# Hybrid encoder layer on eight cores: folded step-size transposes, later cumulative sums, a reordered head-pair loop, and low parts written over the raw weights

## Chip, cores and metric

One Trainium2 chip. The kernel runs on all 8 of its cores; each computes its own 256 of the 2048 tokens (1024 of the prompt, 1024 of the sample) and reads what else it needs of its sequence. The metric is device time in microseconds of the slowest core; lower is better.

## Reference

One encoder layer in fp32. The token mixer has one input projection, whose columns go to 8 heads of neighbourhood attention and to 16 heads of a bidirectional state-space scan; both outputs are concatenated and projected. The channel mixer is a gated MLP with a width-3 convolution on the gate.

```
h = rms_norm(x, norm_mix_pre);  proj = h @ w_in          # q, k, v, z, xbc, dt_raw
att = neighbourhood_attention(rms(q), rms(k), v, rpb)     # 8 heads, windows of 8 x 16 tokens
xbc = silu(depthwise_conv(xbc, conv_w, conv_b))           # 5 taps; x, B, C
dt  = softplus(dt_raw + dt_bias);  a = -exp(a_log)
y   = ssd_scan(x, dt, a, B, C) + flip(ssd_scan(flip ...)) + x * d_skip
y   = rms_norm(y * silu(z))
x1  = x + rms_norm(concat(att, y) @ w_out, norm_mix_post)
h2  = rms_norm(x1, norm_ffn_pre)
f   = gelu(depthwise_conv(h2 @ w_gate, 3 taps)) * (h2 @ w_up)
out = x1 + rms_norm(f @ w_down, norm_ffn_post)
```

`ssd_scan` works in chunks: cumulative sums of dt * a, their exponentials as decays inside a chunk, states at the chunks' ends that are passed on, and outputs from both.

## The kernel before

**Precision.** Each fp32 product is three fp32r products (`three`, L494 to L496): high by high, high by low, low by high. So each unit of weights (128 x 1024 as a rule) goes through three steps before TensorE may use it. SyncE loads it raw (`load`, L424). ScalarE casts it to its high part (`split_to`, L925). POOL (`lo_of`, L1743) or VectorE (`lo_of`, L1288) subtracts the high part from the raw and writes the low part; `lo_on_vector` says which of the two. Units lie in rings: `FRONT = (3, 2)` has 3 raw slots, 2 high and 2 low ones for the projections, `BACK = (4, 3)` has 4, 3 and 3 for the output projection and the FFN. A load waits for the low part of the unit that had its slot (`lo_made(u - slots)`); a cast and POOL's subtraction wait until TensorE has used the unit that had theirs (`weights_used`).

**Front.** TensorE projects two convolution tiles (B) in three pieces, each with a piece of the step sizes dt (`steps`) and sums of squares, then k and q. `turned_steps` (L539) turns dt into token order: 9 tiles, each as two products with a half of the identity, added in the bank. VectorE scales them (`inverse`, L1303, and L1306, whose third result is `dt_scaled` 3) and works out dt and dt * a up to `da_ready`. The cumulative sums (L563 to L571) go to bank 5, and ScalarE reads them after job `("k", 1, 0)`: copies, an Exp into `cs_exp`, a Ln, then `silu(0)`. VectorE waits for `cs_exp` before it goes on behind `conv(1)`.

**Head pairs.** Eight times (`for j in range(NX)`), TensorE projects x tile X0+j in three pieces, and between the pieces does pair j-1: `turned_x`, `others_states` (L642), `window_states` (L666), `outputs`; then the fills, which are projections of v, k, q and z (`FILLS`). VectorE in pair j runs `scan(j - 1)` (weighted inputs, L1436 and L1444; `scale` of the next tile's first columns, L1313; `entering`, L1459 and L1457; `passed_on`, L1475), then `conv` of the tile's first columns (L1351), `scale` of the last, `masked(j)` (L1504), `conv` of the last, `y_of(j - 1)` (L1491 to L1497) and `masses(j)`. ScalarE does `centre`, `silu` (L1017) and `decays` (L1026), and then issues the transfer of the next pair's sums from memory:

```
                    if 1 <= j < NX - 1:
                        act.wait_ge(S["y_done"], j)
                        rows_of_sums(act, j + 1)
```

POOL makes differences of these rows (L1750, `seg_ready`), between its low parts, in the order of the units. `masked(j)` needs `seg_ready`; `conv` needs `centred`, which needs `scale`.

**Attention, output projection, FFN.** 18 attention units follow, then 16 units `out` with two casts of ScalarE per output tile between its reads (L1224, L1227) and the root of the sums of squares (L910). The FFN has 22 iterations of three units: gate (`gu` 2p), up (`gu` 2p+1), down (p-1). In each, ScalarE casts three units (L925), applies Gelu (L1252) and casts the result (L1258); POOL does the low parts of gate and up (two L1743), VectorE that of down (L1288), the gate's taps (L1703 to L1706), the product (L1708, L1710) and the low part of the result (L1712).

Each engine's order is written out by hand, and TensorE's is `JOBS`. `JOB` gives a job's number; `job_done` and `job_read` count jobs by TensorE and by its readers; `turning(n)` is one of three banks.

## Time and profile before

| what | value |
|---|---|
| runs of the kernel | 706.33 us median of 3 (700.76 to 707.72) |
| the profiled execution | 697.65 us; span 695.9 us (core 2; cores 691.5 to 695.9) |
| granted TensorE clock, mean of a core | 0.944 to 0.952 |
| TensorE matmul, busy | 619.7 us (89%) |
| VectorE, busy | 528.8 us (76%) |
| ScalarE, busy | 324.2 us (47%) |
| POOL, busy | 239.7 us (34%) |
| moved by DMA | 73.76 MB |

The durations below come from the profiled execution, its slowest core. It took 1.2% less than the median of the timed runs, so sums are made against 697.65 and then set beside the median. A matmul's end is modelled, so the starts of neighbours tell its pace. "idle before, releaser" is the time an engine stood before an instruction, and what ended it. PEclk is the granted TensorE clock, where 1.0 is 2.4 GHz.

### The profile page before, as it was taken

Reading aid. Unit: us, or ns where it says so; the run is one execution under the profiler, and the core shown is the slowest. Engines: PE = TensorE matmul, PEld = TensorE weight load, DVE = VectorE, ACT = ScalarE, POOL = GpSimd, SP = SyncE. Lnnn points to the kernel's source line nnn. Section 1 sums busy time; section 2 is a strip of 40 time slices with the busy share of each in tenths; the row PEclk is TensorE's granted clock in tenths of the full one; section 3 lists DMA queues with packets and bytes.
Section 4 is the critical chain, followed back from the end, with each engine's and each line's share of the span. In section 5 each row is a group of like instructions: output and inputs, shape, how many; then the busy total and the mean of one; then the engine's idle time right before and its main releaser. Section 6 shows DMA issues by size and latency. Waiting matters only on the chain.

```text
span 695.9 us, 10434 instructions; the slowest of 8 cores (691.5 to 695.9 us)
## 1 busy us (share of the span) xinstructions
PE 619.7 (89%) x4014; PEld 557.3 (80%) x4014; DVE 528.8 (76%) x842; ACT 324.2 (47%) x584; POOL 239.7 (34%) x134
## 2 busy tenths in 40 slices
PE   3987899899996999998888995797889999999995
PEld 3887789799886999998865454796779999999993
DVE  4795917776978779679766658557888888888885
ACT  5752164434435164365446456455544444444443
POOL 3331213312121214213246434103255555555551
PEclk9996889999998999999899998998999999999998
DMA  8500203201212111111226220564345555555541
GB/s 258 177 28 35 61 3 101 92 31 52 65 49 62 49 52 61 49 52 64 91 70 164 74 71 14 164 199 142 121 123 180 182 182 183 182 182 182 182 152 61
DMA packets 26737, 73.76 MB, mean 106 GB/s; under 512 B 2560, under 2 KB 10560, under 8 KB 26688
## 3 DMA queue, kind: packets, MB, share of 16 engines
q1 hardware_dynamic: 23580, 70.96, 33.3%
q10 hardware_dynamic: 3108, 2.13, 1.1%
q8 instruction: 32, 0.52, 0.3%
q14 instruction: 17, 0.14, 0.1%
HBM read 72.00 MB, written 1.08 MB: 105 GB/s over the span
## 4 chain that ended last, share of the span: by engine, by line
PE 53%; DVE 27%; ACT 8%; issue 7%; POOL 3%; DMA 1%; SPq 0%; ACTq 0%; DVEq 0%; POOLq 0%
PE bank L494 13%; PE bank L496 12%; PE bank L495 12%; DVE working L1351 3%; DVE working L1704 3%; DVE normalised_rounded L1288 3%; ACT normalised_rounded L925 2%; DVE working_rounded L1712 2%; POOL weights_rounded L1743 2%; PE bank L880 1%; PE bank L666 1%; PE bank L881 1%; PE bank L882 1%; DVE working L1705 1%; PE bank L539 1%
## 5 line engine op out<-in xcount | busy, mean ns | idle before, releaser
L494 PE MATMUL bank<-normalised_rounded,weights_rounded 128*128 128x344 f32 (+4 forms) x480 | 163.6, 341 | 28.8 <-POOL weights_rounded L1743 14.4
L495 PE MATMUL bank<-normalised_rounded,weights_rounded 128*128 128x344 f32 (+4 forms) x480 | 158.2, 329 | 0.0
L496 PE MATMUL bank<-normalised_rounded,weights_rounded 128*128 128x344 f32 (+4 forms) x480 | 158.0, 329 | 0.0
L1743 POOL TENSOR_TENSOR normalised_rounded<-normalised,normalised_rounded 128x1024 fp32r<-128x1024 f32 (+1 forms) x45 | 106.6, 2372 | 106.7 <-ACT normalised_rounded L925 106.7
L494 PEld LDWEIGHTS bank<-normalised_rounded,weights_rounded 128*128 128x128 f32 x480 | 96.3, 201 | 35.6 <-issue 28.6
L1743 POOL TENSOR_TENSOR weights_rounded<-weights,weights_rounded 128x1024 fp32r<-128x1024 f32 x26 | 62.8, 2414 | 157.9 <-ACT weights_rounded L925 157.9
L925 ACT CAST normalised_rounded<-normalised 128x1024 fp32r<-128x1024 f32 (+1 forms) x82 | 81.8, 1002 | 38.8 <-PE bank L496 38.0
L495 PEld LDWEIGHTS bank<-normalised_rounded,weights_rounded 128*128 128x128 f32 x480 | 96.4, 201 | 3.3
L494 PE MATMUL bank<-inputs_rounded,normalised_rounded 128*128 128x258 f32 (+1 forms) x336 | 97.1, 289 | 1.6 <-POOL normalised_rounded L1743 1.6
L496 PEld LDWEIGHTS bank<-normalised_rounded,weights_rounded 128*128 128x128 f32 x480 | 95.8, 200 | 3.2
L496 PE MATMUL bank<-inputs_rounded,normalised_rounded 128*128 128x258 f32 (+1 forms) x336 | 94.5, 281 | 0.0
L495 PE MATMUL bank<-inputs_rounded,normalised_rounded 128*128 128x258 f32 (+1 forms) x336 | 94.3, 281 | 0.0
L1351 DVE SCALAR_TENSOR_TENSOR working<-working 128x684 f32<-128x684 f32 (+2 forms) x88 | 88.7, 1010 | 6.3 <-ACT working L955 3.9
L494 PEld LDWEIGHTS bank<-inputs_rounded,normalised_rounded 128*128 128x128 f32 x336 | 63.2, 188 | 6.6 <-POOL normalised_rounded L1743 5.7
L495 PEld LDWEIGHTS bank<-inputs_rounded,normalised_rounded 128*128 128x128 f32 x336 | 63.7, 189 | 0.8
L496 PEld LDWEIGHTS bank<-inputs_rounded,normalised_rounded 128*128 128x128 f32 x336 | 63.4, 189 | 0.0
L1712 DVE TENSOR_TENSOR working_rounded<-working,working_rounded 128x256 fp32r<-128x256 f32 x22 | 49.3, 2239 | 15.9 <-ACT working_rounded L1258 15.9
L1288 DVE TENSOR_TENSOR normalised_rounded<-normalised,normalised_rounded 128x1024 fp32r<-128x1024 f32 (+1 forms) x37 | 45.3, 1224 | 15.4 <-ACT normalised_rounded L925 15.4
L1252 ACT ACTIVATE working<-working 128x256 f32<-128x256 f32 x22 | 9.2, 419 | 81.6 <-DVE working L1706 81.6
L1750 POOL TENSOR_TENSOR working<-working 86x1032 f32<-86x1032 f32 x8 | 16.0, 2004 | 87.5 <-DMA working<-sums_by_head 87.5
L1313 DVE TENSOR_TENSOR working<-working 128x688 f32<-128x688 f32 (+2 forms) x22 | 22.7, 1041 | 22.2 <-ACT working L1007 22.2
L1704 DVE TENSOR_SCALAR working<-working 128x256 f32<-128x256 f32 x22 | 38.7, 1760 | 0.8
(240 smaller groups left out, 1229.9 us busy)
## 6 DMA issues: line engine op xcount, KB each, us to landing
normalised<-w_gu SPq DMA_DIRECT2D x44, 512.0 KB, 4.5
weights<-w_proj SPq DMA_DIRECT2D x32, 512.0 KB, 3.7
normalised<-w_down_rows SPq DMA_DIRECT2D x22, 512.0 KB, 3.9
normalised<-w_out_tiles SPq DMA_DIRECT2D x16, 384.0 KB, 4.0
inputs<-x SPq DMA_DIRECT2D x6, 688.0 KB, 13.0
working<-bias SPq DMA_DIRECT2D x16, 240.0 KB
working<-sums_by_head ACTq DMA_DIRECT2D x6, 346.7 KB
inputs<-x SPq DMA_DIRECT2D x2, 516.0 KB, 5.8
```

The costliest lines, as they stand in the source:

```text
L494: mm(out, hi_w, hi, start=first, stop=False)
L495: mm(out, hi_w, lo, start=False, stop=False)
L496: return mm(out, lo_w, hi, start=False, stop=last)
L925: copy(unit_hi(u), unit_raw(u)).then_inc(S["hi_split"], 1)
L1252: activate(at(GELU + p % 2 * OWN, OWN), at(GACC + p % 2 * OWN, OWN), ACT.Gelu_apprx_tanh).then_inc(S["gelu_done"], 1)
L1288: tt(unit_lo(u), unit_raw(u), unit_hi(u).bitcast(F), ALU.subtract).then_inc(S["lo_vector"], 1)
L1313: tt(raw, raw, at(RSTD + o, wide), ALU.mult).then_inc(S["scaled"], 1)
L1351: m = stt(acc, at(RAW[t % 2] + o + i, wide), col("conv_w", 5 * t + i), acc, ALU.mult, ALU.add)
L1704: chained(ts(acc, normed[:, 0:OWN], col("fconv_w", 3 * p), col("fconv_b", p), ALU.mult, ALU.add))
L1712: tt(at_r(F_LO + p % 2 * OWN, OWN), act_, at_r(F_HI + p % 2 * OWN, OWN).bitcast(F), ALU.subtract).then_inc(S["f_lo"], 1)
L1743: tt(unit_lo(u), unit_raw(u), unit_hi(u).bitcast(F), ALU.subtract).then_inc(S["lo_pool"], 1)
L1750: tt(seg, seg, spread(of_pair(QSJ, j)[0:CH], CH), ALU.subtract).then_inc(S["seg_ready"], 1)
```

## The change

Five things are done.

1. `turned_steps` takes 9 products with a folded identity `FOLD` (both halves added, by VectorE) instead of 18 with halves.
2. The cumulative sums stand behind `project("k", 1, 1)`, and ScalarE's reads of them behind job `("bt", 0, 2)`.
3. In the front VectorE does only `conv(0)`'s first columns ahead of `inverse(2)`; POOL's low part of unit k0 and its cast come earlier.
4. In the head-pair loop `scale` of the first columns stands behind `entering` and `passed_on`, `masked` ahead of both taps, `y_of(j - 1)` ahead of the last taps; ScalarE's `decays` stands ahead of `silu`.
5. The low part is written over the raw weights. The rings become `FRONT = (4, 3)` and `BACK = (5, 5)` of raw and high slots; a load waits for `weights_used(u - slots)`, and POOL's subtraction waits for no use. ScalarE casts one unit further ahead. Which engine makes a unit's low part stays as it was.

```diff
-FRONT, BACK = (3, 2), (4, 3)
+FRONT, BACK = (4, 3), (5, 5)
+ON_POOL = 4
...
         def unit_lo(u, o=0, n=None):
-            back, _, s = ring(u)
-            return at_r((B_LO if back else W_LO) + s * 1024 + o, UNITS[u][2] if n is None else n)
+            back, r, _ = ring(u)
+            return at_r((B_RAW if back else W_RAW) + r * 1024 + o, UNITS[u][2] if n is None else n)
...
                 if u - first >= slots:
-                    sp.wait_ge(*lo_made(u - slots))
+                    sp.wait_ge(*weights_used(u - slots))
...
             def turned_steps():
 
+                pe.wait_ge(S["fold"], 1)
                 pe.wait_ge(S["dt_scaled"], 3)
                 for c in range(TILES):
                     at0 = WIN + c * CH if c < NCH else OTHERS + (c - NCH) * P
-                    for half in range(2):
-                        m = mm(banks[7][:, c * 32:c * 32 + 32], at(DT_T + at0, P)[0:64], ident[0:64, half * 32:half * 32 + 32], start=half == 0, stop=half == 1)
+                    m = mm(banks[7][:, c * 32:c * 32 + 32], at(DT_T + at0, P)[0:64], at(FOLD, 32)[0:64], start=True, stop=True)
                 m.then_inc(S["dt_done"], 1)
...
-            project("k", 1, 0)
+            for p in range(2):
+                project("k", 1, p)
...
-            project("k", 1, 1)
             turned_b(0)
...
                 if job == ("conv", 0, 1):
                     squares(2)
                     squares(3)
+                    split_to(UNIT["k", 0] + 1)
...
                 if job == ("conv", 1, 2):
-                    split_to(UNIT["k", 0] + 1)
                     read_steps(2)
...
                 if job == ("k", 1, 0):
+                    silu(0)
+                if job == ("bt", 0, 2):
+                    split_to(UNIT["conv", 2] + 1)
                     act.wait_ge(S["cs_done"], 1)
                     copy(at(CSR, 96), banks[5][:, 0:96]).then_inc(S["cs_copied"], 1)
                     copy(at(RK, 9)[0:CHUNK_KEYS], banks[5][0:CHUNK_KEYS, 480:489])
                     activate(at(EX, 480), banks[5][:, 0:480], ACT.Exp).then_inc(S["cs_exp"], 1)
                     act.wait_ge(S["dt_floor"], 1)
                     activate(at(U_, 96), at(U_, 96), ACT.Ln).then_inc(S["dt_log"], 1)
-                    silu(0)
-                if job == ("bt", 0, 2):
-                    split_to(UNIT["conv", 2] + 1)
                     silu(1)
...
+                    decays(j)
                     silu(X0 + j)
-                    decays(j)
...
                 if (kind, i) in UNIT and job not in JOBS[:5]:
-                    split_to(min(UNIT[kind, i] + 2, U_BACK))
+                    split_to(min(UNIT[kind, i] + 3, U_BACK))
...
             for p in range(FK):
-                if p:
-                    split_to(UNIT["down", p - 1] + 1)
                 if p + 1 < FK:
                     split_to(UNIT["gu", 2 * p + 2] + 1)
...
+                split_to(UNIT["down", p] + 1)
...
+            dve.wait_ge(S["const_in"], 16)
+            tt(at(FOLD, 32)[0:64], ident[0:64, 0:32], ident[0:64, 32:64], ALU.add).then_inc(S["fold"], 1)
...
-            for t in B_TILES:
-                conv(t, last=False)
+            conv(0, last=False)
             inverse(2)
...
             conv(0)
+            conv(1, last=False)
             conv(1)
...
-                else:
-                    scale(X0 + j + 1, last=False)
                 entering(j)
                 passed_on(j)
...
             for j in range(NX):
                 if j:
                     scan(j - 1)
-                else:
-                    scale(X0, last=False)
+                scale(X0 + j, last=False)
+                masked(j)
                 conv(X0 + j, last=False)
                 scale(X0 + j)
-                masked(j)
-                conv(X0 + j)
                 if j == NX - 1:
                     lo_of(UNIT["z", 2])
                 if j:
                     y_of(j - 1)
+                conv(X0 + j)
...
             def lo_of(u):
 
                 pool.wait_ge(S["hi_split"], u + 1)
-                back, _, _ = ring(u)
-                slots = (BACK if back else FRONT)[1]
-                if u - (U_BACK if back else 0) >= slots:
-                    pool.wait_ge(*weights_used(u - slots))
```

**TensorE behind the last q and k products of the front.** L563 to L567 are the cumulative sums and L571 the column sums of keys; the rows with 128x512 are `project("k", 1, 1)`. Before:

```order
L496 MATMUL bank<-normalised_rounded,weights_rounded 128x272
L563 MATMUL bank<-working 128x48 [waits da_ready]
L564 MATMUL bank<-working 128x48
L565 MATMUL bank<-working 128x48
L566 MATMUL bank<-working 128x96
L567 MATMUL bank<-working 128x96
...
L571 MATMUL bank<-working 120x1 [waits vt_rstd]
L571 MATMUL bank<-working 120x1 x8
L494 MATMUL bank<-normalised_rounded,weights_rounded 128x512 [waits lo_pool,job_read]
L495 MATMUL bank<-normalised_rounded,weights_rounded 128x512
```

After, where L496 to L498 are the three products, L566 to L574 the sums, and L586 is `turned_b(0)`:

```order
L498 MATMUL bank<-normalised_rounded,weights_rounded 128x272
L496 MATMUL bank<-normalised_rounded,weights_rounded 128x512 [waits lo_pool,job_read]
L497 MATMUL bank<-normalised_rounded,weights_rounded 128x512
...
L498 MATMUL bank<-normalised_rounded,weights_rounded 128x512
L566 MATMUL bank<-working 128x48 [waits da_ready]
L567 MATMUL bank<-working 128x48
...
L574 MATMUL bank<-working 120x1 [waits vt_rstd]
L574 MATMUL bank<-working 120x1 x8
L586 MATMUL bank<-working 86x128 [waits job_read,silu_done]
```

The sums and their wait for `da_ready` moved behind the 24 products of k1's second piece.

**VectorE in head pair 2.** The names: L1444/L1447 the weighted inputs, L1313/L1314 `scale`, L1459/L1462 and L1475/L1478 `entering` and `passed_on`, L1351/L1354 the taps, L1504/L1507 `masked`, L1491/L1494 the start of `y_of`. Before (rows of the same kind left out):

```order
L1444 TENSOR_TENSOR working<-working 86x256
L1313 TENSOR_TENSOR working<-working 128x688 [waits job_read]
L1459 TENSOR_SCALAR working<-bank,working 128x128 [waits pst_done]
...
L1475 SCALAR_TENSOR_TENSOR working<-working,bank 128x64 [waits dve_step]
L1475 SCALAR_TENSOR_TENSOR working<-working,bank 128x64 x3
L1351 SCALAR_TENSOR_TENSOR working<-working 128x684 [waits centred]
L1351 SCALAR_TENSOR_TENSOR working<-working 128x684 [waits dve_step] x3
L1313 TENSOR_TENSOR working<-working 128x344 [waits job_read]
L1504 TENSOR_TENSOR working<-working 86x516 [waits seg_ready]
...
L1351 SCALAR_TENSOR_TENSOR working<-working 128x344 [waits centred]
L1351 SCALAR_TENSOR_TENSOR working<-working 128x344 [waits dve_step] x3
L1491 TENSOR_TENSOR working<-bank,working 86x3x64 [waits y_done]
```

After:

```order
L1447 TENSOR_TENSOR working<-working 86x256
L1462 TENSOR_SCALAR working<-bank,working 128x128 [waits pst_done]
...
L1478 SCALAR_TENSOR_TENSOR working<-working,bank 128x64 [waits dve_step]
L1478 SCALAR_TENSOR_TENSOR working<-working,bank 128x64 x3
L1314 TENSOR_TENSOR working<-working 128x688 [waits job_read]
L1507 TENSOR_TENSOR working<-working 86x516 [waits seg_ready]
...
L1354 SCALAR_TENSOR_TENSOR working<-working 128x684 [waits centred]
L1354 SCALAR_TENSOR_TENSOR working<-working 128x684 [waits dve_step] x3
L1314 TENSOR_TENSOR working<-working 128x344 [waits job_read]
L1494 TENSOR_TENSOR working<-bank,working 86x3x64 [waits y_done]
...
L1354 SCALAR_TENSOR_TENSOR working<-working 128x344 [waits centred]
L1354 SCALAR_TENSOR_TENSOR working<-working 128x344 [waits dve_step] x3
```

`scale` went behind `passed_on`, `masked` with its wait for `seg_ready` ahead of the first taps, and `y_of` with its wait for `y_done` ahead of the last taps (128x344).

**ScalarE at the end of the output projection.** L1224 and L1227 (L1226 and L1229) read an output tile, L910 (L912) is the root, and w_in10 to w_in14 are the semaphores of the raw slots. Before:

```order
L925 CAST normalised_rounded_50<-normalised_49 128x1024 [waits job_done,w_in10]
L1224 COPY inputs_51<-bank1 128x258
L1227 ACTIVATE working_55<-bank1 128x258
L925 CAST normalised_rounded_50<-normalised_49 128x1024 [waits out_squared,weights_used,w_in11]
L1224 COPY inputs_51<-bank2 128x258 [waits job_done]
L1227 ACTIVATE working_55<-bank2 128x258
L910 ACTIVATE working_55<-bank3,working_55 128x258 [waits out_squared,out_sum]
L925 CAST normalised_rounded_50<-normalised_49 128x1024 [waits job_done,w_in12]
```

After:

```order
L927 CAST normalised_rounded_50<-normalised_49 128x1024 [waits job_done,w_in11]
L1226 COPY inputs_51<-bank0 128x258
L1229 ACTIVATE working_55<-bank0 128x258
L927 CAST normalised_rounded_50<-normalised_49 128x1024 [waits out_squared,weights_used,w_in12]
L927 CAST normalised_rounded_50<-normalised_49 128x1024 [waits job_done,w_in13]
L1226 COPY inputs_51<-bank1 128x258
L1229 ACTIVATE working_55<-bank1 128x258
L927 CAST normalised_rounded_50<-normalised_49 128x1024 [waits out_squared,weights_used,w_in14]
L1226 COPY inputs_51<-bank2 128x258 [waits job_done]
L1229 ACTIVATE working_55<-bank2 128x258
L912 ACTIVATE working_55<-bank3,working_55 128x258 [waits out_squared,out_sum]
```

The casts stand one unit further ahead, and two of them, with waits for w_in13 and w_in14, stand ahead of the last two reads.

## Rows read from the trace of the kernel before

**Rows 1.** Waits of TensorE over the whole span: us in total, times, longest.

```profile
PE bank L494 <- POOL weights_rounded L1743: 14.4, 7, 3.8
...
PE bank L666 <- DVE working L1475: 3.1, 2, 1.7
PE bank L494 <- DVE weights_rounded L1288: 2.6, 1, 2.6
...
PE bank L613 <- ACT working L1104: 1.9, 1, 1.9
```

**Rows 2.** Timeline of TensorE, 55 to 110: start, us, instruction, idle before.

```profile
56.76 7.88 PE L539 MATMUL bank<-working 64*128 64x32 f32 x36 [3.84 <-DVE working L1306]
64.57 0.79 PE L494 MATMUL bank<-normalised_rounded,weights_rounded 128*128 128x512 f32 x1
```

**Rows 3.** Windows: busy us (instructions) of PE, PEld, DVE, ACT, POOL; PEclk, DMA share, GB/s.

```profile
56.00:69.60 13.60, 12.84 (x48) 11.71 (x49) 5.76 (x12) 4.09 (x9) 2.35 (x1) 0.50 0.11 39
...
83.20:93.40 10.20, 10.20 (x38) 9.04 (x38) 3.87 (x11) 5.11 (x8) 0.00 (x0) 0.50 0.00 0
329.00:332.40 3.40, 3.40 (x18) 3.40 (x17) 3.33 (x9) 3.37 (x4) 0.00 (x0) 0.51 0.66 202
```

**Rows 4.** Timeline of ScalarE, 76 to 100.

```profile
88.86 1.28 ACT L1051 ACT_TABLE_LOAD   x1
```

**Rows 5.** Timeline of POOL, 165 to 240.

```profile
199.28 1.91 POOL L1750 TENSOR_TENSOR working<-working 86x1032 f32<-86x1032 f32 x1 [13.04 <-DMA working<-sums_by_head]
201.15 2.39 POOL L1743 TENSOR_TENSOR weights_rounded<-weights,weights_rounded 128x1024 fp32r<-128x1024 f32 x1
...
231.08 1.97 POOL L1750 TENSOR_TENSOR working<-working 86x1032 f32<-86x1032 f32 x1 [14.98 <-DMA working<-sums_by_head]
```

**Rows 6.** Timeline of VectorE, 196 to 226.

```profile
199.41 4.86 DVE L1313 TENSOR_TENSOR working<-working 128x688 f32<-128x688 f32 x1 [3.22 <-ACT working L1007]
...
207.79 3.82 DVE L1351 SCALAR_TENSOR_TENSOR working<-working 128x684 f32<-128x684 f32 x4
...
213.17 4.53 DVE L1351 SCALAR_TENSOR_TENSOR working<-working 128x344 f32<-128x344 f32 x4
217.62 1.14 DVE L1491 TENSOR_TENSOR working<-bank,working 86x192 f32<-86x192 f32 x4
...
220.03 0.56 DVE L1497 TENSOR_TENSOR working<-working 86x384 f32<-86x384 f32 x1
```

**Rows 7.** Timeline of ScalarE and its queue, 165 to 236: the issues of the sums.

```profile
187.88 0.23 ACTq L343 DMA_DIRECT2D working<-sums_by_head  x1
...
217.75 0.23 ACTq L343 DMA_DIRECT2D working<-sums_by_head  x1
```

**Rows 8.** The page's DMA issues: KB each, median us to landing.

```profile
normalised<-w_gu SPq DMA_DIRECT2D x44, 512.0 KB, 4.5
```

**Rows 9.** Timeline of ScalarE, 468 to 482.

```profile
473.75 1.05 ACT L925 CAST normalised_rounded<-normalised 128x1024 fp32r<-128x1024 f32 x1 [0.55 <-PE bank L496]
...
477.32 0.48 ACT L910 ACTIVATE working<-bank,working 128x258 f32<-128x258 f32 x1 [0.79 <-PE bank L826]
```

**Rows 10.** Timelines of POOL, 500 to 530 and 630 to 645.

```profile
508.81 4.91 POOL L1743 TENSOR_TENSOR normalised_rounded<-normalised,normalised_rounded 128x1024 fp32r<-128x1024 f32 x2 [2.28 <-ACT normalised_rounded L925]
518.10 2.41 POOL L1743 TENSOR_TENSOR normalised_rounded<-normalised,normalised_rounded 128x1024 fp32r<-128x1024 f32 x1 [4.37 <-ACT normalised_rounded L925]
...
635.71 2.40 POOL L1743 TENSOR_TENSOR normalised_rounded<-normalised,normalised_rounded 128x1024 fp32r<-128x1024 f32 x1 [1.30 <-ACT normalised_rounded L925]
```

**Rows 11.** Timelines of VectorE, 505 to 524 and 631 to 645.

```profile
511.39 3.41 DVE L1288 TENSOR_TENSOR normalised_rounded<-normalised,normalised_rounded 128x1024 fp32r<-128x1024 f32 x1
...
515.17 0.41 DVE L1704 TENSOR_SCALAR working<-working 128x256 f32<-128x256 f32 x1
...
634.62 1.21 DVE L1288 TENSOR_TENSOR normalised_rounded<-normalised,normalised_rounded 128x1024 fp32r<-128x1024 f32 x1
...
636.20 2.05 DVE L1704 TENSOR_SCALAR working<-working 128x256 f32<-128x256 f32 x1
```

37 lines of the change are left out of this document (20 added, 17 removed).

## Prediction

> **What bounds the kernel now.** I read, in this order: the page's 40 slices (TensorE is nine tenths busy nearly everywhere, with dips in the front and in the head pairs), the waits of TensorE, the timeline of TensorE over the front, the windows for the granted clock, and then, at each place where TensorE stands, the timelines of the engines it waits for. The waits show seven times for POOL's low parts of the weights (14.4 us), one for VectorE's (2.6), two for VectorE's state updates (3.1) and one for ScalarE (1.9) [rows 1]. The timeline of the front shows 3.84 us of waiting ahead of the step-size transposes, 7.88 us of transposes and then weight products at a slow pace [rows 2]. The windows show what such a pause brings: the granted clock is 0.50, TensorE's lower level of 1.2 GHz, from 56 to 69.6 and from 83.2 to 93.4, and 0.51 for 3.4 us after a stall in a head pair [rows 3]. So a stall that goes gives back more than itself: 3.4 us at half speed are 1.7 us lost. In the FFN TensorE does not set the pace alone: a ring through POOL, VectorE and ScalarE is as long as its own work.
>
> **Front.** The wait of 3.84 goes, since the first taps of tile 1 no longer stand ahead of `inverse(2)`. One POOL product of k0 made early removes the first wait for POOL there (about 2.1 of the 14.4 [rows 1]). Nine folded products replace eighteen: half of 7.88 at the same clock, and a quarter, 2.0, at full clock: -5.9. The products from 64.57 [rows 2] to the end of the slow window at 69.6 [rows 3] ran at half clock, and would take half of 5.0: -2.4, a little less as the pause before them isn't quite gone. The second slow stretch, 83.2 to 93.4 [rows 3], holds the cumulative sums and half of `project("k",1,1)`; with the product ahead of the sums that half gives back 2.5, and the wait ahead of the sums (about 1.2) goes. Against it: POOL's k0 subtraction holds `rest_of_h(4)` on VectorE (+1.3); the ScalarE chain behind `da_ready`, three copies and activations with table loads of 1.28 [rows 4], now stands late, in front of `silu(1)`: 0.8; VectorE's low part of tile 2 is 1.8 late because `cs_exp` comes later; and 1.0 for products after the sums at the low clock. Sum: -2.1 -3.8 -5.9 -2.4 -2.5 -1.2 +1.3 +0.8 +1.8 +1.0 = -13.0. What isn't shown is the clock: if it stays at half after the sums all the same, the front gives -8; if no part is late, -17.
>
> **Head pairs.** First the pieces. VectorE's `scale` of pair 2, an instruction of 0.9 when free, took 4.86 beside POOL's differences (1.91) and low part (2.39) and ended 0.7 after them; the last taps took 4.53 beside a subtraction [rows 5, 6], so about 2.1 free. So a two-operand VectorE instruction stands as long as POOL works. Here the page "SBUF — State Buffer" of the Trainium skill (section "Who interferes with whom") has a rule that speaks against this change: the port pair that VectorE and GpSimd share is held for the whole instruction, and issue order decides who blocks. By that rule POOL instructions back to back shut VectorE out in full; by bandwidth sharing they would only stretch it. The row of 4.86 goes with the rule.
>
> Now the loop. `rows_of_sums(j+1)` is issued by ScalarE once pair j's taps are done; the sums land and POOL starts 11.4 us later for the issue of 187.88 and 13.3 later for that of 217.75 [rows 5, 7]; the six of them have a median of 12.0. In the new order the first taps stand behind `masked`, and that behind POOL's differences, so the landing is in the ring from one pair's taps to the next: 12.0 landing, 1.9 differences, 4.8 two low parts back to back, 0.7 end of `scale`, 1.2 `masked`, 3.7 first taps and 0.4 `scale` (207.79 to 211.9), 3.0 `y_of` (217.62 to 220.6), 2.1 last taps [rows 6]: 29.8 us. TensorE needs 26.4 per pair. Before, the first taps did not wait for the sums, and the ring did not bind.
>
> Terms, by the waits [rows 1] and 1.7 of clock for each: pair 0, -3.5 (1.9 waited for ScalarE, 1.7 of clock); pair 2, where the updates waited 3.1 with 1.7 of clock, -3.4, since the ring eats 1.4 of it; pair 3, where 3.8 and 2.6 with two slow stretches are 9.8, gets one wait of 7.1 in their place, as the low part of tile X0+4 still stands behind VectorE's whole chain: -2.7; pairs 5 and 6, +3.4 each, +6.8; pair 7, +3.4 and `silu` with its table load (about 1.0, and 1.28 [rows 4]) with no fill ahead of the transposes: +5.7; the z units, -3.9 (2.4 of the 14.4 and the clock); the start of attention, -2.0, as POOL's last z subtraction no longer stands ahead of the first bias sum. Sum -3.0, between -13 (the ring never binds and the scans cost nothing) and +6 (below).
>
> **Attention** has no edit but five loads beside it instead of four, and the DMA engines are idle there most of the time: 0.
>
> **Output projection.** ScalarE casts one unit pair further ahead, so casts with longer waits stand ahead of its reads. The load of a unit now waits until the unit five back is used: +1.0 (0 to 2). At the end the cast of unit `gu3` waits for a load which can start only when the first half of the last output unit is done, which the cast at 473.75 waited for; it lands 4.5 later [rows 8] and is cast in 1.05: 479.3. The last read and squares stand behind it, and the root behind these, which stood at 477.32 [rows 9]. Counting some 1.4 for them it is 480.7, so +3.4 (0 to 4.5).
>
> **FFN.** ScalarE's, VectorE's and POOL's instructions keep their order; only waits go. Before, the cast of the next gate waits for TensorE, so POOL's second subtraction starts at 635.71, on top of L1704, which takes 2.05 and would take 0.41 [rows 10, 11]. With five high slots that cast doesn't wait, POOL does its two subtractions back to back, and the second covers L1288, as it does once at 508.81: L1288 then took 3.41 (1.21 at 634.62) and L1704 0.41 [rows 10, 11]. The ring grows by 2.2 and loses 1.64: +0.56. The trace has that case: 508.81 to 518.10 is 9.29 [rows 10], and the usual iteration is that less 0.56, 8.73. For 18 of 22 iterations (the first two and the last two run otherwise), 18 x 0.56 = +10.1. Bounds: 0 if the gate's load lands over 5 us after it may start (the median is 4.5 [rows 8]), -2 if POOL loses the port between its two, +12 if all iterations have it.
>
> **Other edits** cost nothing: the `FOLD` sum on VectorE (0.1, ahead of taps that wait for ScalarE), two more table loads (2 x 1.28 on a ScalarE that is half idle), writing over the raw weights (the same instructions). SP's queue has the same number of loads; a load waits longer, but has five slots.
>
> **Sum.** -13.0 -3.5 -3.4 -2.7 +6.8 +5.7 -3.9 -2.0 +1.0 +3.4 +10.1 = -1.5. The profiled execution took 697.65, of which 1.75 lie outside its span of 695.9; I change nothing of these: 696.15. The median of the runs is 706.33, 1.0124 times that execution, so the forecast for the median is 705.
>
> **Rivals.** (1) The ring through the sums doesn't bind, for POOL's holds don't stack and TensorE keeps 26.4 per pair: the 12.5 us of pairs 5 to 7 fall away, 683.65, 692 as a median. For it: before, TensorE waited little in pairs 4 to 6. Against it: the 4.86 of `scale` [rows 6]. (2) POOL's second subtraction doesn't hold L1288 for most iterations, because the load lands late or VectorE gets in between: without the 10.1 it is 686.05, 695 as a median. For it: 4.5 is near 5. Against it: the pair at 508.81 held. (3) Slower: SP's load, now freed by the use of weights and not by a low part, starts just ahead of ScalarE's sums and takes the DMA engines for some 3.3 us of the 4.5 of a load of 512 KB [rows 8]; the sums land after 15.3, the ring is 33.1 in the five pairs 3 to 7: +16.5, 712.65, 721.5 as a median. For it: the 13.3 of the issue at 217.75, just ahead of which weights were being loaded for two fills [rows 5, 7]. Against it: the other five took 12.5 or less. It decides from a landing of 13.8 on, where 1.8 x 5 brings the sum to 7 above before. (4) The change doesn't do what it says in the front: the clock stays at half and the front gives 8, which is inside the range.
>
> **How the numbers follow.** About 1% (7 us) is what a measurement of this kernel can tell from no change. My sum 0.47; rival 1 0.22; rival 2 0.15; rival 3 0.16. Rivals 1 and 2 are faster by over 1%; the sum's own range is 697 to 712, a tenth of it below 699.3: 0.20 + 0.13 + 0.05 = 0.38 faster. Rival 3 over 713.4 is 0.14, the tail of the sum 0.03: 0.17 slower, 0.45 within. The range for eight in ten goes from 689 (both terms of rivals 1 or 2 in part) to 716 (half of rival 3).
>
> **What would show it.** Right: L541 starts without a wait, nine products at full clock; POOL's differences start over 11 us after ScalarE's issue and VectorE's first taps wait for `seg_ready`; TensorE's period in pairs 5 and 6 near 29.8; in the FFN POOL's two subtractions in one row of x2 and L1288 at 3.4, period 9.3. Wrong: periods of 26.4 in pairs 4 to 7, an FFN of 8.7 per iteration, or landings over 14.

## The result and the profile after

The changed kernel takes 718.14 us (median of 4 runs, 715.67 to 723.49) against 703.55 us (4 runs, 700.12 to 707.72) of the kernel before in the same measurement: 1.0215 times, 95% interval 1.0124 to 1.0306. It is slower, where 705 was forecast. The profiled execution took 715.67 us.

In some executions of any of these kernels a few cores show a lower granted clock and take longer, as cores 4 and 5 do here; the ratios leave such executions out as far as they are told apart. So I read core 2, whose clock is the same as before (0.950) and which was the slowest core of the profile before. The view of the cores, with span and mean granted clock:

```profile
core 2: 712.6 us, clock 0.950
...
core 4: 701.1 us, clock 0.917
core 5: 713.9 us, clock 0.907
...
die 0 (median of its cores): 708.1 us, clock 0.950
die 1 (median of its cores): 705.5 us, clock 0.934
```

For the balance I read where each stage starts on all eight cores and take the median of each stage's length. The marks are the first product of `others_states` (L642, after: L644) in each pair, the first transposes of attention (L743, after: L745) and the last of them that TensorE waited for, ScalarE's root of the output projection, and the first Gelu.

| stage | before, us | after, us | change | forecast |
|---|---|---|---|---|
| start to the first `others_states` | 143.9 | 135.0 | -8.9 | -16.5 |
| seven periods of `others_states` and the z units | 216.0 | 223.4 | +7.4 | +0.5 |
| attention | 56.7 | 56.9 | +0.2 | 0 |
| output projection, to the root | 56.7 | 61.5 | +4.8 | +4.4 |
| root to the first Gelu | 24.3 | 24.7 | +0.4 | 0 |
| FFN, to the end | 194.4 | 204.5 | +10.1 | +10.1 |

The seven periods are 26.2, 27.0, 31.8, 26.4, 26.2, 26.1 and 30.1 before and 26.2, 28.4, 32.4, 26.0, 27.7, 29.0 and 32.4 after, and the z units 22.2 and 21.3. The median core ends at 693.9 before and at 707.9 after, 14.0 later. So four stages came out near the forecast, and two together are 14.5 us longer than forecast. The waits of TensorE on core 2 say where [rows 1]:

```profile
PE bank L496 <- DVE weights_rounded L1289: 12.3, 3, 7.4
...
PE bank L627 <- ACT working L1019: 8.0, 5, 2.7
...
PE bank L605 <- ACT working L1015: 4.2, 1, 4.2
PE bank L496 <- ACT working L1009: 3.3, 3, 2.8
```

The waits for POOL (14.4) are 1.8 now, but those for VectorE's low parts are 12.3, and new ones for ScalarE stand ahead of the transposes of x (L627) and in the front (L605). The timeline of TensorE, at the places of [rows 2]:

```profile
55.18 2.16 PE L541 MATMUL bank<-working 64*128 64x32 f32 x18 [1.45 <-DVE working L1307]
...
106.79 1.15 PE L605 MATMUL bank<-working 128*86 128x86 f32 x6 [4.22 <-ACT working L1015]
110.72 0.65 PE L496 MATMUL bank<-normalised_rounded,weights_rounded 128*128 128x344 f32 x1 [2.79 <-ACT working L1009]
```

Nine folded products (18 records) take 2.16 where the old ones took 7.88, and their wait is 1.45 instead of 3.84. That much is as forecast. But at 106.79 and 110.72 stand two waits that the forecast doesn't have, of 4.22 and 2.79. What is behind them shows on SyncE's queue and on ScalarE:

```profile
91.29 0.30 SPq L345 DMA_DIRECT2D working<-sums_by_head  x1
91.64 7.25 SPq L426 DMA_DIRECT2D weights<-w_proj  x2
```

```profile
92.04 0.61 ACT L957 ACTIVATE working<-working 128x258 f32<-128x258 f32 x1
105.00 1.04 ACT L927 CAST weights_rounded<-weights 128x1024 fp32r<-128x1024 f32 x1 [12.35 <-DMA weights<-w_proj]
...
106.23 0.42 ACT L1015 ACTIVATE working<-working 128x258 f32<-128x258 f32 x1
```

ScalarE stood 12.35 us at a cast, with its read of tile 3's job (105.95) and silu of tile 2 (L1015) behind it. The cast is that of unit v0. SyncE issues v0's load only at 91.64, behind the transfer of the sums, and it landed at 104.98, some 13 us later. (The row x2 is two loads; SyncE was done with the first at 98.42.) And the window behind the waits (columns as in [rows 3]) is at half clock again:

```profile
106.80:116.00 9.20, 6.41 (x24) 6.19 (x25) 8.42 (x10) 2.90 (x6) 4.77 (x3) 0.50 0.28 90
```

In the head pairs, the timeline of VectorE from one pair's last taps to the next pair's `scale` (L1314), and that of POOL at the same time (compare [rows 5, 6]):

```profile
238.93 2.40 DVE L1354 SCALAR_TENSOR_TENSOR working<-working 128x344 f32<-128x344 f32 x4
...
246.51 1.02 DVE L1439 TENSOR_TENSOR working<-bank,working 128x512 f32<-128x512 f32 x2 [3.77 <-PE bank L634]
...
252.28 0.61 DVE L1462 TENSOR_SCALAR working<-bank,working 128x128 f32<-128x128 f32 x2 [4.08 <-PE bank L644]
...
254.21 1.75 DVE L1478 SCALAR_TENSOR_TENSOR working<-working,bank 128x64 f32<-128x64 f32 x8
255.88 5.57 DVE L1314 TENSOR_TENSOR working<-working 128x688 f32<-128x688 f32 x1
```

```profile
254.13 1.91 POOL L1746 TENSOR_TENSOR working<-working 86x1032 f32<-86x1032 f32 x1 [24.12 <-DMA working<-sums_by_head]
256.01 4.71 POOL L1739 TENSOR_TENSOR weights_rounded<-weights,weights_rounded 128x1024 fp32r<-128x1024 f32 x2
```

POOL does the differences and two subtractions back to back, 254.13 to 260.7, and `scale` takes 5.57. VectorE's idle time ended with TensorE (3.77 and 4.08), and no wait for POOL's differences is in its waits at all. But POOL's group starts when the sums have landed, and `scale` ends 0.7 after that group. The issues of the sums, from ScalarE's timeline, stand right behind the last taps, and they close the ring:

```profile
241.38 0.23 ACTq L345 DMA_DIRECT2D working<-sums_by_head  x1
...
272.08 0.23 ACTq L345 DMA_DIRECT2D working<-sums_by_head  x1
```

From the one to the other are 12.75 us to POOL's start, 6.6 of POOL, 0.7 to the end of `scale` at 261.4, and 10.6 of `masked`, taps, `scale` and `y_of`: 30.7. The five such intervals of core 2 are 30.8, 29.0, 29.0, 30.7 and 28.8. In four of them `scale` is held until POOL's group ends; in the third it started behind POOL (229.84) and took 0.91.

The end of the output projection on ScalarE [rows 9]: casts wait for DMA, and the root starts at 482.76, which is 62.6 after the last attention transposes that TensorE waited for, where it was 56.0.

```profile
468.29 0.83 ACT L927 CAST normalised_rounded<-normalised 128x768 fp32r<-128x768 f32 x1 [3.10 <-DMA normalised<-w_out_tiles]
...
478.06 1.04 ACT L927 CAST normalised_rounded<-normalised 128x1024 fp32r<-128x1024 f32 x1 [2.82 <-DMA normalised<-w_gu]
...
482.76 0.48 ACT L912 ACTIVATE working<-bank,working 128x258 f32<-128x258 f32 x1 [1.32 <-PE bank L828]
```

In the FFN POOL's two subtractions are one row, L1289 is held and L1704 is free, and POOL's rows are 9.33 apart [rows 10, 11]:

```profile
608.49 4.95 POOL L1739 TENSOR_TENSOR normalised_rounded<-normalised,normalised_rounded 128x1024 fp32r<-128x1024 f32 x2 [4.38 <-ACT normalised_rounded L927]
617.82 4.95 POOL L1739 TENSOR_TENSOR normalised_rounded<-normalised,normalised_rounded 128x1024 fp32r<-128x1024 f32 x2 [4.38 <-ACT normalised_rounded L927]
```

```profile
611.11 3.41 DVE L1289 TENSOR_TENSOR normalised_rounded<-normalised,normalised_rounded 128x1024 fp32r<-128x1024 f32 x1
...
614.90 0.41 DVE L1704 TENSOR_SCALAR working<-working 128x256 f32<-128x256 f32 x1
```

### The profile page after: what moved, and what is told of

Same layout as the page of the kernel before. It is cut to its first block, busy times and chain, and to the rows that moved or that the text cites. A ratio compares the mean times of both kernels' runs of the same rounds, so it can differ in the third digit from the quotient of the medians.

```text
span 713.9 us, 10333 instructions; the slowest of 8 cores (699.5 to 713.9 us)
## 1 busy us (share of the span) xinstructions
PE 627.4 (88%) x3996; PEld 567.5 (79%) x3996; DVE 514.5 (72%) x843; ACT 325.1 (46%) x586; POOL 241.8 (34%) x134
## 3 DMA queue, kind: packets, MB, share of 16 engines
q1 hardware_dynamic: 23580, 70.96, 32.8%
## 4 chain that ended last, share of the span: by engine, by line
PE 54%; DVE 25%; ACT 10%; issue 5%; DMA 4%; POOL 1%; SPq 0%; ACTq 0%; DVEq 0%; POOLq 0%
PE bank L496 12%; PE bank L497 11%; PE bank L498 11%; DVE working L1314 5%; DVE working L1354 4%; PE bank L882 3%; PE bank L883 3%; PE bank L884 3%; DMA weights<-w_proj 2%; ACT weights_rounded L927 2%; PE bank L644 2%; DVE normalised_rounded L1289 1%; ACT normalised_rounded L927 1%; DVE normalised_rounded L1297 1%; DVE working L1478 1%
## 5 line engine op out<-in xcount | busy, mean ns | idle before, releaser
L496 PE MATMUL bank<-normalised_rounded,weights_rounded 128*128 128x344 f32 (+4 forms) x480 | 162.4, 338 | 34.6 <-DVE normalised_rounded L1297 15.6
L498 PE MATMUL bank<-normalised_rounded,weights_rounded 128*128 128x344 f32 (+4 forms) x480 | 157.0, 327 | 0.0
L1739 POOL TENSOR_TENSOR normalised_rounded<-normalised,normalised_rounded 128x1024 fp32r<-128x1024 f32 (+1 forms) x45 | 110.3, 2458 | 115.7 <-ACT normalised_rounded L927 115.6
L496 PEld LDWEIGHTS bank<-normalised_rounded,weights_rounded 128*128 128x128 f32 x480 | 95.0, 198 | 41.4 <-issue 26.1
L496 PE MATMUL bank<-inputs_rounded,normalised_rounded 128*128 128x258 f32 (+1 forms) x336 | 100.5, 299 | 0.0
L498 PE MATMUL bank<-inputs_rounded,normalised_rounded 128*128 128x258 f32 (+1 forms) x336 | 100.4, 299 | 0.0
L497 PE MATMUL bank<-inputs_rounded,normalised_rounded 128*128 128x258 f32 (+1 forms) x336 | 100.3, 299 | 0.0
L497 PEld LDWEIGHTS bank<-normalised_rounded,weights_rounded 128*128 128x128 f32 x480 | 95.1, 198 | 3.3 <-issue 0.2
L498 PEld LDWEIGHTS bank<-normalised_rounded,weights_rounded 128*128 128x128 f32 x480 | 95.1, 198 | 2.9
L927 ACT CAST normalised_rounded<-normalised 128x1024 fp32r<-128x1024 f32 (+1 forms) x82 | 80.9, 1001 | 25.3 <-DMA normalised<-w_out_tiles 12.4
L1354 DVE SCALAR_TENSOR_TENSOR working<-working 128x684 f32<-128x684 f32 (+2 forms) x88 | 69.4, 790 | 4.6 <-ACT working L957 2.2
L497 PEld LDWEIGHTS bank<-inputs_rounded,normalised_rounded 128*128 128x128 f32 x336 | 71.3, 212 | 0.9
L496 PEld LDWEIGHTS bank<-inputs_rounded,normalised_rounded 128*128 128x128 f32 x336 | 71.3, 212 | 0.9
L498 PEld LDWEIGHTS bank<-inputs_rounded,normalised_rounded 128*128 128x128 f32 x336 | 71.3, 212 | 0.0
L1289 DVE TENSOR_TENSOR normalised_rounded<-normalised,normalised_rounded 128x1024 fp32r<-128x1024 f32 (+1 forms) x37 | 54.5, 1487 | 6.7 <-ACT normalised_rounded L927 6.5
L957 ACT ACTIVATE working<-working 128x684 f32<-128x684 f32 (+2 forms) x22 | 17.4, 798 | 89.0 <-DVE working L1314 89.0
L1314 DVE TENSOR_TENSOR working<-working 128x688 f32<-128x688 f32 (+2 forms) x22 | 40.5, 1849 | 14.4 <-ACT working L1009 14.4
L1712 DVE TENSOR_TENSOR working_rounded<-working,working_rounded 128x256 fp32r<-128x256 f32 x22 | 38.1, 1734 | 13.2 <-ACT working_rounded L1258 13.2
```

What stands on the lines that cost most here:

```text
L496: mm(out, hi_w, hi, start=first, stop=False)
L497: mm(out, hi_w, lo, start=False, stop=False)
L498: return mm(out, lo_w, hi, start=False, stop=last)
L927: copy(unit_hi(u), unit_raw(u)).then_inc(S["hi_split"], 1)
L1289: tt(unit_lo(u), unit_raw(u), unit_hi(u).bitcast(F), ALU.subtract).then_inc(S["lo_vector"], 1)
L1314: tt(raw, raw, at(RSTD + o, wide), ALU.mult).then_inc(S["scaled"], 1)
```

## The experiments

Each run was measured beside the kernel before on the same chip, and ratios are to that. Beside runs 1 to 4 the kernel before took 704.21 us at its fastest, where it took 700.12 beside the changed kernel, so what an edit gains over the changed kernel is read from the stages and from the end of the median core (changed kernel: 707.9), and not from the distance to 1.0215. The stage lengths are medians over the eight cores, by the marks above, from one profile of each run. "Pairs and z" is the sum of the seven periods and the z units: 216.0 before, 223.4 after.

**1. One cast in the front (e1_front_cast).**

```diff
-                    split_to(min(UNIT[kind, i] + 3, U_BACK))
+                    split_to(min(UNIT[kind, i] + (2 if job in (("conv", 3, 0), ("conv", X0, 0)) else 3), U_BACK))
```

> Edit: the changed kernel, but at the jobs of tile 3 and of tile X0 ScalarE casts one unit less far ahead, as before. Theory: in the changed kernel ScalarE stood 12.35 us at 92 to 105 for the load of unit v0, which SyncE issues only behind the transfer of the sums, and TensorE lost 4.2 + 2.8 us of waits and about 4.6 to half clock behind it. Then the start of the first others_states falls from 136 to about 126 and the kernel gets 9 to 11 us faster than the changed one (718 to about 708). Rival: the load only hides another wait at the same place (the conv_done of the C tiles, or the sums' differences), so that the start moves by under 3 us and the kernel by under 3.

Measured: 709.62 us, ratio 1.0044 (1.0006 to 1.0081); the first `others_states` starts at 129.9 instead of 135.0. ScalarE (core 2) no longer stands for the load; the read at 93.15 and silu at 94.26 come 12 us earlier than in the changed kernel, and the cast waits for nothing of DMA:

```profile
93.15 0.38 ACT L1009 COPY working<-bank 128x264 f32<-128x264 f32 x1 [2.39 <-PE bank L498]
94.26 0.42 ACT L1015 ACTIVATE working<-working 128x258 f32<-128x258 f32 x1 [0.73 <-DVE working L1354]
...
101.13 1.04 ACT L927 CAST weights_rounded<-weights 128x1024 fp32r<-128x1024 f32 x1 [5.92 <-PE bank L605]
```

The median core ends at 701.6, 6.3 earlier. The cause is shown, but it is worth 5 to 6 of the 9 to 11 that I expected; a wait of 1.4 for ScalarE at the same place and one of 2.2 ahead of the first transposes of x came up behind it.

**2. The wait ahead of the gate's cast (e2_ffn_gate_cast).**

```diff
                 if p + 1 < FK:
+                    if p:
+                        act.wait_ge(*weights_used(UNIT["gu", 2 * p]))
                     split_to(UNIT["gu", 2 * p + 2] + 1)
```

> Edit: the changed kernel, but ScalarE's cast of the next gate's weights waits again until TensorE has used the gate's. Theory: POOL's second subtraction, back to back with the first, holds VectorE's L1289 (3.41 us) and makes the ring 9.3; with the wait back it covers L1704 instead (2.05), L1289 falls to 1.21, and from the first Gelu to the end it is 194 as before instead of 204.6: 10 us faster than the changed kernel (718 to 708). Rival: the FFN is longer because a load now waits for the use of the unit five back, and the cast's place doesn't matter: then the FFN stays at 204, with ScalarE waiting for DMA.

Measured: 707.17 us, ratio 0.9883 (0.9823 to 0.9944); the FFN takes 193.4 instead of 204.5. By the view of a line's instructions (minimum, median and maximum in ns), here the low part on VectorE and the first tap:

```profile
L1291 DVE TENSOR_TENSOR normalised_rounded<-normalised,normalised_rounded x37: 948/1211/1226, 444.5 to 686.3; 128x1024 fp32r<-128x1024 f32 x25, 128x768 fp32r<-128x768 f32 x12
```

```profile
L1706 DVE TENSOR_SCALAR working<-working x22: 414/2044/2062, 502.8 to 682.4; 128x256 f32<-128x256 f32 x22
```

One wait put back is worth 11 us. The load's wait for use, which stayed, costs nothing here.

**3. The casts of the output projection (e4_out_casts).**

```diff
-                split_to(UNIT["out", 2 * n] + BACK[1] + 1)
+                split_to(UNIT["out", 2 * n] + 4)
...
-                    split_to(UNIT["out", 2 * n] + BACK[1] + 2)
+                    split_to(UNIT["out", 2 * n] + 5)
```

> Edit: the changed kernel, but in the output projection ScalarE casts as far ahead as before (two units less). Theory: the casts that stand ahead of the reads wait for loads (13.4 us of ScalarE's waits for w_out_tiles), so the root comes 62.6 us after the last attention unit instead of 55.9; with the old places it comes back to 56 to 57: 5 to 6 us faster than the changed kernel. Rival: the loads themselves are late, since they wait for use instead of a low part, and the stage keeps 61 or more.

Measured: 713.41 us, ratio 0.9996 (0.9943 to 1.0048); the stage takes 57.4 instead of 61.5, and the median core ends at 703.7, 4.2 earlier. The theory holds; the size is 4.1 and not 5 to 6, since on the eight cores of the changed kernel the stage took 60.2 to 62.8, and core 2 is one of the longest. (The 3.3 in the expectation of run 5 is from a reading of 60.7.)

**4. masked behind the first taps (e3_masked_back).**

```diff
                 scale(X0 + j, last=False)
-                masked(j)
                 conv(X0 + j, last=False)
                 scale(X0 + j)
+                masked(j)
```

> Edit: the changed kernel, but masked(j) stands behind the first taps and scale again, so that the first taps do not wait for the rows of sums. Theory: the ring from one pair's taps over the transfer of the sums (29.1 us per pair on POOL) sets pairs 4 to 7; with the edit the transfer has some 5 us of cover, so POOL's differences come every 26 to 27 us, TensorE no longer waits for silu at turned_x (2.2 + 1.3 + 2.7 + 1.7), and the pairs take 5 to 6 us less. Rival: y_of's place ahead of the last taps is what makes the ring long, and masked's place is worth under 2 us.

Measured: 726.52 us, ratio 1.015 (0.9963 to 1.0336). Cores 2 and 3 of its profile have a clock of 0.87. On the cores 4 to 7, with 0.944 to 0.952, pairs and z take 227.6, 230.6, 233.0 and 229.2, a median of 229.9, where the same four cores have 225.1 to 225.8 in the runs 1 to 3, whose pairs are those of the changed kernel. So the pairs got 4 to 5 us longer and not 5 to 6 shorter, and what was expected of this edit fell. It doesn't take the sums out of the ring, though. `masked` moved from one place to another between the end of `scale` and the last taps, and `scale` stayed ahead of both, where POOL's group holds it. On core 7 `scale` went from 251.14 to 256.91 beside a group that started at 249.62, the intervals between the issues are 29.3 to 30.6 (27.8 to 30.1 in the changed kernel), and the stretch from the end of `scale` to the next issue is 11.7 instead of 10.6. The rival, that y_of's place makes the ring long, was left to run 6.

**5. The three edits together (e5_three_back).** Its edit is that of 1, 2 and 3.

> Edit: the changed kernel with the three edits of the runs before together: ScalarE's casts in the front one unit less far ahead at tiles 3 and X0, the wait ahead of the next gate's cast, the output projection's casts as before. Theory: the three stages add (front to the first others_states 5.1 less, output projection 3.3 less, FFN 11 less, medians over the cores): 707.9 less 19.4 is 688.5 as the median core's span, 2.5% under the changed kernel and 0.5 to 1% under the kernel before. Rival: they don't add, since a stage that starts earlier finds its loads less far along: then the end is above 692.

Measured: 695.85 us, ratio 0.9897 (0.9866 to 0.9928); the median core ends at 688.5. That is the expected number: the three add.

**6. y_of behind the last taps (e6_y_back).**

```diff
+                conv(X0 + j)
                 if j:
                     y_of(j - 1)
-                conv(X0 + j)
```

> Edit: the run e5_three_back, and y_of(j-1) stands behind the last taps again. Theory: in the pairs 5 to 7 the ring is the taps' end, silu, turned_x, the weighted inputs, others_states, the scan, scale held by three POOL instructions, both taps, and y_of inside it (28 to 29 us); masked's place is not in it. y_of costs 3.0 there, but the taps' end is followed by silu, which stands behind decays and two table loads on ScalarE (257.65 to 261.32 around an end of 260.92), so that only 0.5 to 1.5 of the 3.0 comes back per pair: the five periods 28.6, 32.5, 27.8, 29.7 and 32.5 fall by 3 to 6 in sum. Rival: the ring is TensorE's or POOL's, and nothing falls.

Measured: 690.35 us, ratio 0.9838 (0.9786 to 0.9891). Periods 26.2, 26.6, 32.9, 28.2, 26.2, 27.8 and 32.8 with z at 21.3: 222.0 in sum, where e5_three_back has 225.7. That is 3.7 less, inside the 3 to 6; `y_of` is in the ring, and TensorE's waits for silu on core 2 fall from 7.1 us in five (e5_three_back) to 2.9 in two.

**7. silu ahead of decays (e7_y_back_silu_first).**

```diff
-                    decays(j)
                     silu(X0 + j)
+                    decays(j)
```

> Edit: the run e6_y_back, and ScalarE does silu ahead of decays again. Theory: now all of y_of's 3.0 comes out of the ring, which is then under TensorE's 26.2: no wait for silu at turned_x (before 2.2, 1.3, 2.7, 1.7) is left, the sum of the periods 5, 6 is 52.5 instead of 57.5, and it is 2 to 4 us faster than e6_y_back. Rival: decays was put ahead for masses, and with it behind silu others_states or outputs wait instead: no gain over e6_y_back.

Measured: 694.2 us, ratio 0.9891 (0.9848 to 0.9934); pairs and z 224.2. Periods 5 and 6 are 54.3 in sum and not 52.5, and nothing was gained; this order is 2.2 us longer in the pairs and 1.8 in the front. The rival is nearer. What waits instead isn't settled: core 2 shows 1.85 for ScalarE ahead of the transposes of v and up to 4.0 ahead of the z units.

**8. The whole old order of the pairs (e8_old_pairs).** The edit, on e5_three_back: `scale(X0 + j + 1, last=False)` ahead of `entering`, `masked` behind `scale`, `y_of` behind the last taps, `decays` behind `silu`.

> Edit: the run e5_three_back with the whole head-pair order of the kernel before on VectorE and ScalarE (scale ahead of entering, masked behind scale, y_of behind the last taps, decays behind silu). Theory: scale's place too is in the ring, since it is what POOL's three instructions hold (5.1 instead of 0.9); ahead of entering it is held only when POOL is early, as at 199.41 in the kernel before. Pairs and z together come to 216 as in the kernel before, 6 to 8 less than in e5_three_back, and the kernel is the fastest of the four, some 2% under the kernel before. Rival: scale ahead of entering makes the updates wait (1.4 and 1.7 in the kernel before, each with 1.7 of half clock), and e7_y_back_silu_first is as fast or faster by 2 to 3 us.

Measured: 704.94 us, ratio 1.0033 (1.0 to 1.0065); pairs and z 226.3 (taken whole, the cores range from 224.4 to 235.6; in e5_three_back from 222.9 to 230.1). This fell: the order of the kernel before, which had 216.0, is with the new rings and casts the slowest of runs 5 to 8. The timelines of POOL and VectorE show why; `scale` is an instruction of 0.9 when free:

```profile
276.94 1.91 POOL L1751 TENSOR_TENSOR working<-working 86x1032 f32<-86x1032 f32 x1 [23.76 <-DMA working<-sums_by_head]
278.81 4.72 POOL L1744 TENSOR_TENSOR weights_rounded<-weights,weights_rounded 128x1024 fp32r<-128x1024 f32 x2
```

```profile
277.15 7.12 DVE L1316 TENSOR_TENSOR working<-working 128x688 f32<-128x688 f32 x1 [2.82 <-ACT working L1009]
```

POOL's two low parts follow the differences at once, and `scale` stands 7.12 us with the state updates behind it; TensorE waits 12.4 us in five waits for these (L1480). In the kernel before the second subtraction started 8 to 13 us behind the first. So it is the time of the casts, and not only the order, that costs in the pairs.

**9. Casts two ahead (e9_cast_two_ahead).**

```diff
-                    split_to(min(UNIT[kind, i] + (2 if job in (("conv", 3, 0), ("conv", X0, 0)) else 3), U_BACK))
+                    split_to(min(UNIT[kind, i] + 2, U_BACK))
```

> Edit: the run e6_y_back, with ScalarE's casts everywhere in the projections two units ahead instead of three, as before. Theory: in the changed kernel both low parts of a pair are ready when the rows of sums land, so POOL does differences and two subtractions back to back (6.6 us) and holds scale (5.1 us for 0.9) inside the ring; with the cast one unit later the second subtraction runs by itself 8 to 10 us later, as in the kernel before. Pairs 3 to 7 and z, 195.8 us in e6_y_back, fall by 3 to 6. Rival: with a high ring of three slots the cast is early anyway, and the low parts stay together: under 1 us.

Measured: pairs and z 219.0 (222 in e6_y_back), 3.0 less, at the lower end of the expectation. Its runs (718.66 us median of 4, the profiled one 685.93) are too few for a ratio, so the profile has to decide: the median core ends at 680.0 against 686.1. The subtractions stand apart again. But they are later, too: on core 2 TensorE waits 21.4 us in eight waits for POOL's low parts of the projections' weights, which it waited for nowhere in e6_y_back. One wait went and another took its place.

**10. The cast waits for use (e10_cast_waits_use).**

```diff
-                    slots = (BACK if back else FRONT)[1]
+                    slots = (BACK if back else FRONT)[1] if back or u < 3 else 2
```

> Edit: the run e9_cast_two_ahead, and each cast of the projections waits until TensorE has used the unit two back, as in the kernel before. Theory: the second subtraction is now as late as before in every pair; POOL shows the x2 rows nowhere, and the pairs with z take at most what e9 takes, nearest to 216 as before. Rival: with the new order on VectorE the later low part is late for TensorE (waits of L496 for POOL of 2 to 4 us, as before), and it is 2 to 5 us slower than e9_cast_two_ahead.

Measured: 687.17 us, ratio 0.9759 (0.9667 to 0.985); pairs and z 219.2, the same as in 9. Two ahead alone sets the casts' time, and this wait adds nothing. What the rival said of late low parts is so, but it was so in run 9 already:

```profile
PE bank L496 <- POOL weights_rounded L1741: 19.1, 8, 5.6
```

**11. Old order and old casts (e11_old_pairs_old_casts).** The edits of 9 and 10 on e8_old_pairs.

> Edit: the run e8_old_pairs, with casts two ahead and waiting for the use of the unit two back, so that head-pair order and cast times are those of the kernel before, while loads, rings, front, output projection stay. Theory: pairs 1 to 7 with z come back from 226.3 to 216 as in the kernel before, which shows that the early casts and not the rings cost the 10 us there. The kernel's median core ends at 682 to 684, the fastest so far. Rival: the loads' wait for use (four raw slots) is what disturbs the pairs, and it stays over 222.

Measured: 686.0 us, ratio 0.9748 (0.969 to 0.9806); the median core ends at 678.5. Both are the lowest of all, but run 10, with 687.17 and 679.3, is the same within the noise. Pairs and z take 214.9. Beside the rows of experiment 8:

```profile
269.95 1.91 POOL L1751 TENSOR_TENSOR working<-working 86x1032 f32<-86x1032 f32 x1 [14.03 <-DMA working<-sums_by_head]
271.82 2.39 POOL L1744 TENSOR_TENSOR weights_rounded<-weights,weights_rounded 128x1024 fp32r<-128x1024 f32 x1
279.99 2.40 POOL L1744 TENSOR_TENSOR weights_rounded<-weights,weights_rounded 128x1024 fp32r<-128x1024 f32 x1 [5.79 <-ACT weights_rounded L927]
```

```profile
268.90 0.88 DVE L1316 TENSOR_TENSOR working<-working 128x688 f32<-128x688 f32 x1 [2.82 <-ACT working L1009]
```

The second subtraction stands 5.8 us behind the first, `scale` is at 0.88 since it runs ahead of POOL's group, and the same order of VectorE takes 11.4 us less. So with the old order the early casts cost these 11.4 us, and the rings and the loads' wait for use cost nothing there. Against run 10, whose casts are the same, the old places of `scale`, `masked` and `decays` are worth 4.3 in the pairs, and TensorE's waits for POOL's low parts fall from 19.1 to 10.7. Nearly all of it is lost ahead of them: the first `others_states` starts at 131.3 here and at 127.8 in run 10.

**12. The new order alone (e12_before_new_pairs).** The kernel before, with the four moves of the changed kernel in the pairs of VectorE and ScalarE.

> Edit: the kernel before with only the head-pair order of the changed one on VectorE and ScalarE (scale behind the scan, masked ahead of both taps, y_of ahead of the last taps, decays ahead of silu). Theory: the ring over silu and turned_x gets y_of's 3.0 and scale's 0.9 longer; with the subtractions apart (4.3 us of hold and not 6.6) it is about 27 to 28 us against TensorE's 26.2: the pairs 1 to 7 with z go from 216 to 216 to 222, and the start of the first others_states stays at 143.9. Rival: without the early casts the new order is free or gains, since the waits of 1.4 and 1.7 ahead of L666 go: 210 to 215.

Measured: 705.57 us, ratio 1.0051 (1.0021 to 1.0081). The first `others_states` starts at 140.2, 3.7 earlier, which I hadn't expected here, though the prediction has -3.5 for pair 0. Pairs and z take 227.9, 11.9 more than before and more than my 216 to 222, and the median core ends at 700.7 instead of 693.9. So the new order is slower by itself. Its holds are only 2 us each, at `scale` and in `y_of`:

```profile
258.34 2.82 DVE L1313 TENSOR_TENSOR working<-working 128x688 f32<-128x688 f32 x1
...
268.28 2.80 DVE L1496 TENSOR_TENSOR working<-working 86x384 f32<-86x384 f32 x1
```

They are enough for the ring: from the issue of the sums at 245.91 to the next at 274.04 are 28.1 us, with 10.3 to POOL's start, 4.2 of differences and one subtraction, 0.7, and 12.9 to the issue, against TensorE's 26.2. But TensorE hardly waits for silu here (0.8 us on core 2). It waits for the low parts on POOL, 20.8 us where the kernel before has 14.4 [rows 1], and at the longest wait of 6.02 in pair 7 the kernel before had 2.9:

```profile
PE bank L494 <- POOL weights_rounded L1740: 20.8, 9, 6.0
```

Which of the four moves makes the low parts later wasn't tested.

## Why the prediction was wrong

**What held.** The folded transposes went from 7.88 to 2.16 (forecast 2.0). The FFN's term, +10.1, came out to the tenth on the median of the cores, by the named mechanism: POOL's second subtraction back to back, L1289 at 3.41, L1704 at 0.41; run 2 turns it off with one wait. The output projection, +4.4, measured +4.8 (+6.6 on core 2), by casts that wait for loads. In run 12, which has the new order alone, the first `others_states` starts 3.7 earlier, where -3.5 was put for pair 0; by which wait wasn't looked at. And the ring of the head pairs, 29.8 in the forecast, is 28.8 to 30.8 on core 2, by the pieces that were named; pairs 5 and 6 grew by 7.1 there (6.8 forecast) and by 4.4 on the median of the cores. The page "SBUF — State Buffer" of the Trainium skill (section "Who interferes with whom") says that the port pair is held for a whole instruction and that issue order decides who blocks; the traces agree, with `scale` at 7.12 us behind three POOL instructions in run 8 and at 0.88 ahead of them in run 11.

**First step that failed: the front, -13.0 and -3.5.** The sum priced ScalarE's chain behind the cumulative sums and VectorE's low part, but not the cast that the new lookahead puts ahead of ScalarE's read of tile 3. The step on SP's queue said "a load waits longer, but has five slots"; in the front it has four, and v0's load stands behind the transfer of the sums on SyncE, which no slot helps. ScalarE stood 12.35 us. Run 1, which takes the cast back at two jobs, returns 5.1 of the 7.6 us that this stage was better in the forecast than in the run. Runs 9 and 10, with all casts two ahead, start the first `others_states` at 128.8 and 127.8, which is 15.1 and 16.1 before the old 143.9; 16.5 was forecast. So the other terms of the front add up about right, and the lookahead is the whole miss, within what single profiles show.

**Second: the head pairs, +0.5 where +7.4 came.** The ring through the landing of the sums is there, but it was booked wrongly. It doesn't bind by a wait of VectorE for the differences, of which there is none; it binds by the hold of `scale`, which ends when POOL's group ends, and so by the time at which the sums land. If `scale` took its free 0.9, the four held intervals of core 2 would be 26.2, 24.5, 26.0 and 23.8 (an estimate from the same rows), not above TensorE's 26.2. TensorE meets the ring as a wait for silu, behind the last taps. No run changes the landing alone; run 6 shortens the ring by `y_of` and run 9 by one subtraction, and both shorten the pairs.

What made the sum come out too low are the gains that I booked beside it, all from core 2's waits. Pair 2 was to give back -3.4, with the ring eating 1.4 of it; the ring ate all of it. Its period on core 2 is 29.1 after 29.2, with 2.16 us of waiting for silu, and on the median of the cores it grew by 1.4, since there it had been only 27.0 and had little to give. Pair 3 was to give -2.7, one wait of 7.1 in place of two and their slow stretches. The wait came, at 7.37, and with it a slow stretch that the sum has at nothing:

```profile
208.20:218.60 10.40, 4.99 (x18) 5.02 (x19) 6.46 (x12) 7.70 (x9) 0.00 (x0) 0.51 0.14 44
```

The products from 213.6 to 218.6 ran at the granted 0.51, half speed, which costs some 2.5 us (an estimate). Core 2's period fell by 1.6, and the median grew by 0.6. Pair 7, the z units and the start of attention, +5.7 -3.9 -2.0 = -0.2, came to +1.4 for the last period and the z units. Here waits of 3.01, 1.68 and 1.81 took the turn of those that were counted as gone.

**What makes the pairs long.** Two things, each of which does it alone: the new order with the old casts takes 227.9 (run 12), the old order with the new casts 226.3 (run 8), both together 223.4 to 225.7, neither 214.9 (run 11). From 225.7 down, `y_of`'s place is 3.7 (run 6), the casts' time 3.0 (run 9) and the other three places 4.3 (run 11 beside run 10); with the old order the casts' time alone is 11.4 (run 11 beside run 8). On core 2 TensorE stands for another engine each time: with both for silu and VectorE's low parts (8.0 and 12.3), with the new casts alone for the state updates (12.4), with the new order alone for POOL's low parts (20.8). The prediction had both causes in its one ring, with 4.8 for two subtractions back to back. It didn't say that the new lookahead puts them together, and so not that either half alone would make the pairs long.

**The rival of a slower kernel** had 721, near the measured 718, by a cause that isn't what happened: sums that land after 15.3 us. On core 2 they landed, and POOL started, after 10.9 to 12.8. It was near by its number alone, which is luck.

**Where the change's parts stand.** The front's parts are good: the first `others_states` is at 131.3 in run 11, from 143.9. The new order of the pairs is bad by itself (run 12), though it brings the first `others_states` 3.7 forward; the new order for the first pair alone wasn't tried. The casts further ahead are bad in all three places (runs 1, 3, and 11 against 8), and the missing wait in the FFN costs 11 (run 2). Low parts over the raw weights, with loads that wait for use, cost nothing that shows in run 11. That run leaves out the early casts, the new order and the missing wait, and beats both kernels.

## To carry to other kernels

Before an engine's instruction is moved ahead, list what it waits for, and what of the same engine stands behind it: an early cast that waits for a load stops all reads on that engine. When a wait goes on an engine that shares a port with another, ask beside which instruction its work now falls; a wait that seems useless may be what keeps the two apart. A wait removed is worth its length only if the next wait at that place is known to be shorter. And an experiment that is to cut a ring has to take something out of it: `masked`, moved from one place in VectorE's order to another in the same stretch (run 4), stayed in it.
